# An encoder layer's second norm: the norm of the last tile moved ahead of two low parts, one operand's rounding moved ahead of casts

### Which function is being tuned?

```python
x = x + (g_a * a + g_b * b) @ w_out[l]
h = rmsnorm(x, norm_ffn[l])
x = x + (jax.nn.silu(h @ w_ffn_gate[l]) * (h @ w_ffn_up[l])) @ w_ffn_down[l]
```

### What was edited?

On VectorE the second norm of tile 7 goes ahead of the low parts of S2 and S3 of the third pair (index 2). On ScalarE the rounding of the FFN's second operand (FRONT + 1) and the cast of A12 go ahead of the casts of those two sums. The two lists that count the order follow.

```diff
@@ -149,12 +149,12 @@
 DVE_LOWS = ([(part, 0) for part in PURE * 2] + [("A22", 1), ("A11", 1), ("A12", 1)]
-            + [(part, 2) for part in ("A22", "A11", "S2", "S3", "A12")]
+            + [(part, 2) for part in ("A22", "A11", "A12", "S2", "S3")]
             + [(part, 3) for part in ("A11", "A12", "S2", "S3", "A22", "S1", "S4")])
...
-           + [(part, 2) for part in ("A22", "A11", "S2", "S3", "A12", "S1")]
+           + [(part, 2) for part in ("A22", "A11", "A12", "S2", "S3", "S1")]
@@ -2045,9 +2045,9 @@
                 quarter_his(s, 2, 0, ("A22", "A11"))
                 second_stats(s, 6)
+                operand_hi(s, FRONT + 1)
+                quarter_his(s, 2, 0, ("A12",))
                 sum_his(s, 2, ("S2", "S3"))
-                quarter_his(s, 2, 0, ("A12",))
-                operand_hi(s, FRONT + 1)
                 operand_hi(s, FRONT + 2)
                 second_stats(s, 7)
@@ -2596,10 +2596,10 @@
                 second_norm(s, 6)
                 add_projected(s, 7)
-                sum_lows(s, 2, ("S2", "S3"))
                 last_sum(s, 2)
                 quarter_low(s, 2, "A12")
                 second_norm(s, 7)
+                sum_lows(s, 2, ("S2", "S3"))
                 quarter_low(s, 3, "A11")
```

### Where does the old version spend its time?

One profiled execution on the slowest core, in us unless ns is written; L12 is line 12 of the kernel. 1 busy time (PEld: TensorE's weight loads), 2 busy tenths in 40 slices (PEclk: granted clock), 3 DMA queues, 4 the chain that ended last, 5 costly groups with the idle time before them and its releaser, 6 DMA issues. The chain is left out here.

```text
span 2547.2 us, 33052 instructions
## 1 busy us (share of the span) xinstructions
PE 2503.1 (98%) x11936; PEld 2063.7 (81%) x11936; DVE 1288.9 (51%) x1784; ACT 1034.9 (41%) x2000; POOL 1707.2 (67%) x1269
## 2 busy tenths in 40 slices
PE   7999999999999999999989999999999999999998
PEld 6788888888888888888778887888878888888887
DVE  7853546654422222388877435556453222223758
ACT  5224554444433233345552245534454233233445
POOL 7666456544888888756577754564468888887543
PEclk9999999999999999999999999999999999999999
DMA  4444446472233333474453535555622333334534
GB/s 148 157 142 140 154 150 186 154 258 83 75 108 100 103 108 99 132 229 153 136 164 106 155 103 162 159 180 178 227 91 79 107 104 100 109 103 164 192 124 145
DMA packets 329025, 354.40 MB, mean 139 GB/s; under 512 B 30369, under 2 KB 236065, under 8 KB 327329
## 3 DMA queue, kind: packets, MB, share of 16 engines
q1 hardware_dynamic: 327136, 347.99, 42.9%
q10 hardware_dynamic: 1728, 4.30, 0.5%
HBM read 250.85 MB, written 101.38 MB: 138 GB/s over the span
## 5 line engine op out<-in xcount | busy, mean ns | idle before, releaser
L1209 PE MATMUL ps<-S,t_hi 128*128 128x512 f32 (+2 forms) x2340 | 921.6, 394 | 13.1 <-DVE S L2160 3.9
L1211 PE MATMUL ps<-S,t_lo 128*128 128x512 f32 (+2 forms) x2340 | 908.8, 388 | 0.0
L1210 PE MATMUL ps<-S,t_hi 128*128 128x512 f32 (+2 forms) x2340 | 908.1, 388 | 0.0
L1209 PEld LDWEIGHTS ps<-S,t_hi 128*128 128x128 f32 x2340 | 442.6, 189 | 109.2 <-issue 12.7
L1211 PEld LDWEIGHTS ps<-S,t_lo 128*128 128x128 f32 x2340 | 442.2, 189 | 89.3
L1210 PEld LDWEIGHTS ps<-S,t_hi 128*128 128x128 f32 x2340 | 442.7, 189 | 85.6 <-issue 1.0
L980 POOL TENSOR_TENSOR t_lo<-wraw,t_hi 128x512 fp32r<-128x512 f32 x185 | 247.8, 1339 | 212.5 <-ACT t_hi L1713 209.3
L980 POOL TENSOR_TENSOR t_lo<-wraw_ff,t_hi 128x512 fp32r<-128x512 f32 x225 | 291.4, 1296 | 78.8 <-ACT t_hi L1713 74.7
L980 POOL TENSOR_TENSOR t_lo<-R,t_hi 128x512 fp32r<-128x512 f32 x154 | 220.7, 1438 | 180.8 <-ACT t_hi L1713 180.8
L1713 ACT CAST t_hi<-wraw_ff 128x512 fp32r<-128x512 f32 x225 | 139.8, 623 | 373.9 <-PE ps L1211 372.1
L1209 PE MATMUL ps<-t_hi,d_hi 128*128 128x512 f32 x616 | 241.2, 391 | 1.4 <-POOL t_lo L980 1.4
(11 more groups left out here) (182 smaller groups left out, 3916.2 us busy)
## 6 DMA issues: line engine op xcount, KB each, us to landing
d_raw<-d_rows SPq DMA_DIRECT2D x154, 256.0 KB, 3.3
d_rows<-act_f SPq DMA_DIRECT2D x110, 256.0 KB, 2.1
wraw_ff<-w_ffn_up SPq DMA_DIRECT2D x44, 512.0 KB, 4.6
R<-w_ffn_down SPq DMA_DIRECT2D x88, 256.0 KB, 3.3
wraw<-w_in SPq DMA_DIRECT2D x42, 512.0 KB, 5.8
sp_rows<-gst SPq DMA_DIRECT2D x80, 256.0 KB, 2.4
wraw_ff<-w_ffn_gate SPq DMA_DIRECT2D x40, 512.0 KB, 4.9
wo_raw<-w_out SPq DMA_DIRECT2D x36, 512.0 KB, 4.4
```

The lines of the kernel that those rows point to most:

```text
L1209: nc.tensor.matmul(o_ps, w[0], r[0], start=begins, stop=False, skip_group_check=True)
L1210: nc.tensor.matmul(o_ps, w[0], r[1], start=False, stop=False, skip_group_check=True)
L1211: return nc.tensor.matmul(o_ps, w[1], r[0], start=False, stop=ends, skip_group_check=True)
```

### How long did it take before?

| what | value |
|---|---|
| median of 3 runs | 2548.97 us |
| profiled execution, its own time | 2549.19 us |
| its span | 2547.2 us |
| TensorE matmul busy | 2503.1 us, 98% |
| VectorE, ScalarE, GpSimd busy | 1288.9 us, 1034.9 us, 1707.2 us |
| mean granted TensorE clock | 0.995 of full speed |
| chain that ended last | matmul lines 1209, 1210 and 1211, 10% each, VectorE 1% |

### What was predicted before the run?

TensorE, busy for 98% of the span, was taken to set the end. A loss of about 1.2 us per sequence, 2 to 3 us in two, on 2548.97 us gave 2551.5 us, range 2548.0 to 2555.0 us.

### Did it help?

About level: a run takes 0.22% more time than it did.

The kernel with the change took 2554.39 us (median of 20 runs, 2551.41 to 2556.95) against 2548.89 us before (20 runs, 2546.43 to 2552.27): a ratio of 1.0022 with a 95% interval of 1.0015 to 1.0029, so 3.8 to 7.4 us slower. The profiled execution took 2556.27 us, its span 2554.3 us.

What follows compares the result with a forecast made beforehand.

Steps and rivals of the forecast that it cites:

- The second hole closes, the first grows to 3.3 to 5 us: TensorE's idle times at FFN start: before tile 7's transposes, 2.31 us, vanishes; before S2's leading product, 0.71 us, grows.
- The wait of 0.71 us was ended by S2's low and not by the operand's low part that the page names: TensorE idle before S2's leading product: S2's low, ending near 643.5, releases it; the page's t_lo had ended at 642.88.
- The earlier rounding of the second operand does not end that wait: ScalarE's earlier rounding brings the operand's low part forward 1.5 us, but S2's leading product no longer waits for it.
- 0.3 to 2 us lost per sequence, about 1.2 likely: Net loss at FFN start: one TensorE hole of 3.3 to 5 us against 3.02 us for both before.
- The half clock is a wash: Some us at half clock after the hole, now from S2's leading product on, cost about the same as before.

### Why was the prediction right in direction and mechanism, and short in size?

The main cause of the slower time: the third pair's low part of S2, which TensorE's second FFN product (the leading product of S2) waits for, was put behind tile 7's norm, while that product still stands ahead of tile 7's transposes in TensorE's queue. TensorE's idle time at the start of the FFN went from 3.0 to 4.8 or 4.9 us per sequence, 3.6 us for two. Shown by moving one instruction: with the rest of the change kept and only that low put back ahead of the norm, the kernel took 2545.37 us, against 2554.39 with the change and 2548.89 to 2550.33 before.

- *The second hole closes, the first grows to 3.3 to 5 us.* Right. The wait for tile 7, 2.31 us, is gone, and the wait ahead of S2's product went from 0.71 to 4.82 us.
- *The wait of 0.71 us was ended by S2's low and not by the operand's low part that the page names.* Right in the releaser. S2's product began 0.10 us after that low ended in the kernel before (643.42 and 643.52), with the change (about 647.35 and 647.45) and with the low put back (643.86 and 643.96), however long the operand's low part had been done: 0.6, 5.3 and 0.7 us.
- *The earlier rounding of the second operand does not end that wait.* Right, but it has an effect that was left out: with ScalarE's new order alone the first hole was 0.25 us and not 0.71, as GpSimd's subtraction was over when S2's low began and the low took 0.68 us and not 1.17; the time, 2548.45 us, cannot be told from before. With VectorE's order alone the kernel was at its slowest, 2557.08 us.
- *0.3 to 2 us lost per sequence, about 1.2 likely.* This term was mis-sized: the holes alone grew by 1.8 us per sequence. I had allowed the norm and the low their times alone or beside GpSimd and took a value between; both ran beside GpSimd, the norm in 1.77 us and the low in 1.74, against 1.28 and 0.68 where GpSimd did not hold them up.
- *The half clock is a wash.* Not shown, and the timed runs speak against it. The half clock is a real part of the changed kernel's time: with the hole filled by 24 matmuls that change no result the clock stayed at full and the kernel took 2550.85 us, 3.5 less. The kernel before pays for a half clock too, 1.3 to 2.9 us per sequence in two traces against 1.1 to 2.2 with the change. But the mean granted clock over the span was 0.9964 in 27 timed runs of the kernel before and 0.9953 in the 20 with the change, and among those 27 a run was about 1.8 us shorter for each 0.001 of clock. By that the 0.0011 between the kernels is worth some 2 us, an estimate. (The 27 runs are those timed beside the experiments; for the 20 timed beside the change no clock is on record.)
- *The time.* Forecast 2551.5 us, 2548.0 to 2555.0; measured 2554.39, inside the range. The forecast loss of 2 to 3 us is under the measured 3.8 to 7.4. Within 0.2% was given 0.78 and slower by more 0.16; the measured 0.22% lies just beyond that bound, its interval on both sides.

What stays open: of the median difference of 5.5 us the idle time accounts for 3.6 in the traces. The 2 us estimated for the clock would make up the rest, but no run separates them, and the four traces do not show them. In these the stretches from the FFN's first product to its first matmul of 512 columns, idle time and half clock together, grew by 3.3 us in one pair of traces and by 0.6 in the other, where the kernel before ran close to its slowest and the changed one close to its fastest. The parts of the span outside of these stretches varied by up to 3.8 us from one profiled execution to another (2516.6 to 2520.4 us in the eight), without order by kernel.

### What carries over to other kernels?

Before a producer is moved ahead of others on one engine, read the order in which the consumer's queue takes the results: to bring the input of the third job forward is worth nothing if the input of the second then comes later. List all semaphores behind a wait and date each by the trace; the releaser that a page names can have been done microseconds before. Where two results compete, split the pair: here one of the two lows was needed at once and the other could wait, and that order was faster than both kernels (ratio 0.9984 to the kernel before).

### What did the runs show of the hardware?

The granted clock fell to 0.50 (1.2 GHz) during or after idle stretches of 2.3 to 5.4 us. The price per sequence varied for the same program, from 1.3 to 2.9 us in the kernel before and from 1.1 to 2.2 with the change. With holes of 0.21, 0.65 and 0.75 us, or with 24 unneeded matmuls in the hole, the clock stayed at 1.00 (2.4 GHz). The Trainium skill, "TensorE: Matmul & The Clock Gate", Part 1, says that the gate goes by how busy the array has been recently and knows those two levels; these windows agree, as they show both levels and the lower one after idle time.

VectorE's subtraction of two SBUF tensors of 128x512 took 0.68 us with S2's low put back, and 1.74 us with the change, where GpSimd's subtractions ran beside it. The Trainium skill, "SBUF — State Buffer", section "SBUF: two separate sides", says that a VectorE instruction with two SBUF inputs and a GpSimd instruction that reads SBUF exclude each other on one shared pair of ports: the one that starts first holds it for its whole length, and the other waits. The trace agrees: with the change GpSimd's two subtractions beside the norm and S2's low took 3.47 us, while one that did not wait took 1.27 to 1.30, and S2's low ended about half a microsecond after the second of them (646.80 and 647.34). With S2's low put back, VectorE began 0.01 us ahead of GpSimd's next instruction, and there it was GpSimd's that took longer, 1.83 us against the 1.28 of the same one with the change.
